# Eight taps of a 31-tap depthwise convolution moved from VectorE to GpSimd, and its channel sums from TensorE to VectorE

### Which function is being tuned?

```python
def conv_module(a, b, conv_w, conv_b, ln_w, ln_b):
    u = a * jax.nn.sigmoid(b)
    y = lax.conv_general_dilated(
        u, conv_w[:, None, :], window_strides=(1,), padding=[(CONV_WIDTH - 1, 0)],
        dimension_numbers=("NWC", "WIO", "NWC"), feature_group_count=CONV_CH) + conv_b
    yf = y.astype(jnp.float32)
    mu = jnp.mean(yf, axis=-1, keepdims=True)
    var = jnp.mean(jnp.square(yf - mu), axis=-1, keepdims=True)
    yn = (yf - mu) * lax.rsqrt(var + EPS) * ln_w + ln_b
    return jax.nn.silu(yn)
...
    merged = jnp.concatenate([y_conv, y_ret], axis=-1).astype(h.dtype)
    return merged @ w_out
```

### Which lines change?

GpSimd computes a partial sum `c_part` of taps 23 to 30 for channel groups 2 and 3: eight multiplications and seven additions of 128x512, right after it has built its tables. VectorE leaves those 16 taps out and adds `c_part` once. VectorE also adds the four channel groups together before each of the two channel sums, so that TensorE sums one group in place of four. The sum for the mean stands ahead of the fourth value slab, and the slab's split (`lo(26)`) behind VectorE's sum; the low parts of the values stand behind the sum of the squares; ScalarE squares ahead of copying the values. The row spread stands after the first half of output slab 28 in place of ahead of it. The pieces of taps between the splits get one or two taps fewer.

```diff
@@ -124,6 +124,7 @@
 
 
 TAPS_FIRST = 9
+TAPS_TAIL = 8
 OUT1_ORDER = (2, 3, 0, 1)
 C3_COLS = [(5 + w) * HALF + 256 * j for j in range(2) for w in (1, 2)] + [5 * HALF, 5 * HALF + 256]
 SB_START = I_ZV + 1
@@ -203,7 +204,7 @@
         xn0 = cursor[0]
         xn = new("xn", [P, TB, D])
         gain = new("gain", [P, D])
-        r_row = new("r_row", [P, 2, S])
+        r_row = c_prod = new("r_row", [P, 2, S])
         diag = new("diag", [P, TB, P])
         cols = new("cols", [P, COLS])
         cols_g, cols_a, cols_b = cols[:, 0:COLS_G], cols[:, COLS_G:COLS_G + ROWS_A], cols[:, COLS_G + ROWS_A:COLS]
@@ -250,6 +251,7 @@
         qkr = at("qkr", [P, TB, HALF], kv0 + 3 * D)
         ry_sq = at("ry_sq", [P, TB, HALF], kv0 + 3 * D)
         c_sq = at("c_sq", [P, 4, S], t0)
+        c_part = at("c_part", [P, 2, S], m1)
         c_out = at("c_out", [P, 4, S], t0)
 
 
@@ -364,7 +366,7 @@
         ret_s, dec_ready, s_dec_ready, ret_pv = sem("ret_s"), sem("dec_ready"), sem("s_dec_ready"), sem("ret_pv")
         ry_centred, ry_squared, ry_ready, ry_t = sem("ry_centred"), sem("ry_squared"), sem("ry_ready"), sem("ry_t")
         ret_hi, ret_lo = sem("ret_hi"), sem("ret_lo")
-        conv_step = sem("conv_step")
+        conv_step, conv_tail, c_summed = sem("conv_step"), sem("conv_tail"), sem("c_summed")
         conv_mean, conv_centred = sem("conv_mean"), sem("conv_centred")
         conv_squared, conv_var, conv_normed = sem("conv_squared"), sem("conv_var"), sem("conv_normed")
         conv_out, conv_hi, conv_lo = sem("conv_out"), sem("conv_hi"), sem("conv_lo")
@@ -585,6 +587,18 @@
             pool.tensor_copy(dist[:, S:S + P], dist[:, 0:P]).then_inc(dist_set, 1)
 
             pool.wait_ge(dist_set, 1)
+            pool.wait_ge(cols_loaded, 16)
+            pool.wait_ge(u_ready, 2)
+            for k in range(CONV_W - TAPS_TAIL, CONV_W):
+                first = k == CONV_W - TAPS_TAIL
+                taps = cols_b[:, 4 * k + 2:4 * k + 4].unsqueeze(2).broadcast_to([P, 2, S])
+                after(pool.tensor_tensor(c_part[:, :, :] if first else c_prod[:, :, :], u_pad[:, 2:4, k:k + S], taps, ALU.mult))
+                if not first:
+                    ins = pool.tensor_tensor(c_part[:, :, :], c_part[:, :, :], c_prod[:, :, :], ALU.add)
+                    if k < CONV_W - 1:
+                        after(ins)
+            ins.then_inc(conv_tail, 1)
+            pool.wait_ge(conv_tail, 1)
             pool.wait_ge(s_dec_ready, RET_HEADS)
             load_gain(G_F)
             pool.dma_start(ln_g[:, :], a["sgu_ln_g_2"].squeeze(0).partition_broadcast(P)).then_inc(sgu_loaded, 16)
@@ -961,30 +975,26 @@
             keys(I_K2 + 3, 1, m2_t)
             ret_transpose()
             pe.wait_ge(s_dec_ready, RET_HEADS)
-            for j in range(4):
+            for j in range(3):
                 values_slab(I_V2 + j, j, m2_t)
 
             pe.wait_ge(const_ready, 3)
-            pe.wait_ge(conv_step, 4 * CONV_W)
+            pe.wait_ge(c_summed, 1)
             pe.wait_ge(ret_lo, 1)
+            pe.matmul(feat(3)[:, 0:S], ones[:, :], c_part[:, 0, :], start=True, stop=True).then_inc(conv_mean, 1)
+            values_slab(I_V2 + 3, 3, m2_t)
             pe.wait_ge(k2_lo, 4)
-            for tb in range(TB):
-                for c in range(4):
-                    mm = pe.matmul(feat(3 - 2 * tb)[:, 0:P], ones[:, :], c_acc[:, c, tb * P:(tb + 1) * P], start=c == 0, stop=c == 3)
-                mm.then_inc(conv_mean, 1)
-
-            pe.wait_ge(ret_lo, 1)
             pe.wait_ge(v2_lo, 2)
             form_b_rows(I_OUT1, 2 * OUT1_ORDER[0], x_t, (0,), True, False)
-            pe.wait_ge(conv_squared, 2)
+            pe.wait_ge(c_summed, 2)
             for tb in range(TB):
-                for c in range(4):
-                    mm = pe.matmul(feat(0)[:, tb:tb + 1], c_sq[:, c, tb * P:(tb + 1) * P], ones[:, 0:1], start=c == 0, stop=c == 3)
+                mm = pe.matmul(feat(0)[:, tb:tb + 1], c_part[:, 0, tb * P:(tb + 1) * P], ones[:, 0:1], start=True, stop=True)
             mm.then_inc(conv_var, 1)
             pe.wait_ge(v2_lo, 4)
             form_b_rows(I_OUT1, 2 * OUT1_ORDER[0], x_t, (1,), True, False).then_inc(slab_used, 1)
+            form_b_rows(I_OUT1 + 1, 2 * OUT1_ORDER[1], x_t, (0, 1), False, False, kks=(0,))
             spread(ROW_CONV, feat(2))
-            form_b_rows(I_OUT1 + 1, 2 * OUT1_ORDER[1], x_t, (0, 1), False, False).then_inc(slab_used, 1)
+            form_b_rows(I_OUT1 + 1, 2 * OUT1_ORDER[1], x_t, (0, 1), False, False, kks=(1,)).then_inc(slab_used, 1)
             pe.wait_ge(conv_lo, 1)
             for j in (2, 3):
                 mm = form_b_rows(I_OUT1 + j, 2 * OUT1_ORDER[j], x_t, (0,), False, j == 3)
@@ -1394,7 +1404,6 @@
             act.activation(k_split[0][0][:, :, :], kT[:, :, :], ACT.Copy).then_inc(k1_hi, 1)
             hi(27)
             hi(28)
-            values(1, I_V2 + 3)
 
             def conv_square(tb):
                 t = slice(tb * P, (tb + 1) * P)
@@ -1403,6 +1412,7 @@
 
             conv_square(0)
             conv_square(1)
+            values(1, I_V2 + 3)
             hi(29)
             hi(30)
             for tb in range(TB):
@@ -1847,7 +1857,7 @@
             done = [0]
             order = [(k, c) for k in range(TAPS_FIRST) for c in (0, 1)]
             for k in range(CONV_W):
-                order += [(k, 2), (k, 3)] + [(k + TAPS_FIRST, c) for c in (0, 1) if k + TAPS_FIRST < CONV_W]
+                order += [(k, c) for c in (2, 3) if k < CONV_W - TAPS_TAIL] + [(k + TAPS_FIRST, c) for c in (0, 1) if k + TAPS_FIRST < CONV_W]
             order = [(k, c, order.index((k - 1, c)) if k else None) for k, c in order]
 
             def conv(n):
@@ -1896,7 +1906,7 @@
             lo(9)
             memory_split_lo(N_MEM, mem_h, mem_l, range(4, KD))
             lo(10)
-            conv(16)
+            conv(14)
 
             def ret_decay(hd):
                 dve.wait_ge(ret_s, hd + 1)
@@ -1939,7 +1949,7 @@
                 ret_decay(2 * j)
                 ret_decay(2 * j + 1)
                 lo(18 + j)
-                conv((11, 10, 10, 9)[j])
+                conv((10, 10, 10, 9)[j])
             k_lo(0)
             dve.wait_ge(ret_pv, RET_HEADS)
             heads = [feat(2 + tb).rearrange("p (g e) -> p g e", e=RET_DV) for tb in range(TB)]
@@ -1965,7 +1975,7 @@
             lo(23)
             k_lo(2)
             lo(24)
-            conv(10)
+            conv(9)
             k_lo(3)
             for f in range(4):
                 dve.wait_ge(ret_hi, 2 + f - f % 2)
@@ -1974,17 +1984,27 @@
                                                xh[:, 4 + f, :].bitcast(F32), ALU.mult, ALU.subtract)
             ins.then_inc(ret_lo, 1)
             lo(25)
-            conv(9)
+            conv(len(order))
+            dve.wait_ge(conv_step, len(order))
+            dve.wait_ge(conv_tail, 1)
+            after(dve.tensor_tensor(c_acc[:, 2:4, :], c_acc[:, 2:4, :], c_part[:, :, :], ALU.add))
+
+            def channel_sum(x):
+
+                after(dve.tensor_tensor(c_part[:, :, :], x[:, 0:2, :], x[:, 2:4, :], ALU.add))
+                dve.tensor_tensor(c_part[:, 0, :], c_part[:, 0, :], c_part[:, 1, :], ALU.add).then_inc(c_summed, 1)
+
+            channel_sum(c_acc)
             lo(26)
-            conv(len(order))
             lo(27)
-            value_rests(1, v2_lo)
-
+            dve.wait_ge(conv_mean, 1)
             for tb in range(TB):
                 t = slice(tb * P, (tb + 1) * P)
-                dve.wait_ge(conv_mean, tb + 1)
-                dve.scalar_tensor_tensor(c_acc[:, :, t], feat(3 - 2 * tb)[:, 0:P].unsqueeze(1).broadcast_to([P, 4, P]), -1.0 / HALF,
+                dve.scalar_tensor_tensor(c_acc[:, :, t], feat(3)[:, t].unsqueeze(1).broadcast_to([P, 4, P]), -1.0 / HALF,
                                          c_acc[:, :, t], ALU.mult, ALU.add).then_inc(conv_centred, 1)
+            dve.wait_ge(conv_squared, 2)
+            channel_sum(c_sq)
+            value_rests(1, v2_lo)
             lo(28)
             dve.wait_ge(conv_var, 1)
             after(dve.tensor_scalar(nv, feat(0)[:, 0:TB], 1.0 / HALF, EPS, ALU.mult, ALU.add))
```

### Where does the old version spend its time?

One profiled execution on the slowest core, in us unless ns is written; L12 is line 12 of the kernel. 1 busy time (PEld: TensorE's weight loads), 2 busy tenths in 40 slices (PEclk: granted clock), 3 DMA queues, 4 the chain that ended last, 5 costly groups with the idle time before them and its releaser, 6 DMA issues.

```text
span 910.9 us, 12836 instructions
## 1 busy us (share of the span) xinstructions
PE 901.4 (99%) x5160; PEld 787.4 (86%) x5160; DVE 661.6 (73%) x920; ACT 504.2 (55%) x584; POOL 24.3 (3%) x69
## 2 busy tenths in 40 slices
PE   9999999999999999999999999999999999999997
PEld 8888998889888888888888988888899888888886
DVE  5799999987577666656967996646686676565665
ACT  6796435655555444445656757744464654544444
POOL 1600010000000000000000000000000000000000
PEclk9999999999999999999999999999999999999999
DMA  9746555454355666654755455455453456666551
GB/s 353 253 159 223 183 199 185 139 185 140 92 186 186 195 199 197 190 185 153 238 188 183 159 166 183 152 175 187 173 185 103 144 183 191 196 193 197 189 185 47
DMA packets 101280, 164.38 MB, mean 180 GB/s; under 512 B 2736, under 2 KB 71088, under 8 KB 101104
## 3 DMA queue, kind: packets, MB, share of 16 engines
q1 hardware_dynamic: 100528, 161.71, 54.2%
q0 software_dynamic: 560, 1.84, 0.7%
q10 hardware_dynamic: 144, 0.16, 0.1%
HBM read 162.65 MB, written 1.05 MB: 180 GB/s over the span
## 4 chain that ended last, share of the span: by engine, by line
PE 92%; DVE 5%; DMA 2%; ACT 1%; issue 1%; SPq 0%; DVEq 0%; ACTq 0%
PE ps L609 20%; PE ps L611 19%; PE ps L610 19%; PE ps L646 18%; PE ps L650 9%; DVE w_lo L1719 1%; DVE c_acc L1865 1%; DMA w_ring<-in_w_in 1%; PE ps L737 1%; DMA head_raw<-in_head 1%; PE ps L857 0%; ACT w_hi L1227 0%; PE ps L774 0%; DVE mem_l L1734 0%; PE ps L826 0%
## 5 line engine op out<-in xcount | busy, mean ns | idle before, releaser
L1719 DVE TENSOR_TENSOR w_lo<-w_ring,w_hi 128x2048 fp32r<-128x2048 f32 x146 | 333.4, 2288 | 114.2 <-ACT w_hi L1227 113.2
L1227 ACT ACTIVATE w_hi<-w_ring 128x2048 fp32r<-128x2048 f32 x146 | 278.6, 1911 | 88.3 <-DMA w_ring<-in_w_in 27.3
L646 PE MATMUL ps<-xx,w_hi 128*128 128x512 f32 x720 | 171.8, 391 | 0.3
L646 PEld LDWEIGHTS ps<-xx,w_hi 128*128 128x128 f32 x720 | 133.3, 188 | 27.4 <-issue 0.7
L609 PE MATMUL ps<-w_hi,xx 128*128 128x512 f32 x304 | 120.2, 395 | 0.0
L611 PE MATMUL ps<-w_hi,xx 128*128 128x512 f32 x304 | 118.6, 390 | 0.0
L610 PE MATMUL ps<-w_lo,xx 128*128 128x512 f32 x304 | 118.5, 390 | 0.0
L650 PEld LDWEIGHTS ps<-xx,w_lo 128*128 128x128 f32 x720 | 92.3, 191 | 3.5
L650 PE MATMUL ps<-xx,w_lo 128*128 128x256 f32 x720 | 93.4, 283 | 0.0
L609 PE MATMUL ps<-w_hi,ff_h 128*128 128x512 f32 (+1 forms) x218 | 84.7, 389 | 0.0
L610 PE MATMUL ps<-w_lo,ff_h 128*128 128x512 f32 (+1 forms) x218 | 84.6, 388 | 0.0
(11 more groups left out here) (339 smaller groups left out, 1335.9 us busy)
## 6 DMA issues: line engine op xcount, KB each, us to landing
w_ring<-in_w_in SPq DMA_DIRECT2D x34, 1024.0 KB, 5.1
w_ring<-in_mlp_up_w SPq DMA_DIRECT2D x16, 1024.0 KB, 5.6
w_ring<-in_mlp_down_w SPq DMA_DIRECT2D x16, 1024.0 KB, 4.9
w_ring<-in_w_gate_ffn SPq DMA_DIRECT2D x11, 1024.0 KB, 5.3
w_ring<-in_w_up_ffn SPq DMA_DIRECT2D x11, 1024.0 KB, 5.3
w_ring<-in_w_down_ffn SPq DMA_DIRECT2D x11, 1024.0 KB, 4.9
w_ring<-in_xkv_w SPq DMA_DIRECT2D x8, 1024.0 KB, 5.4
w_ring<-in_w_out SPq DMA_DIRECT2D x8, 1024.0 KB, 4.8
```

What stands on the lines that cost most here:

```text
L646: pe.matmul(feat(bank + b), wh[:, k, b * P:(b + 1) * P], xx[:, k, :, :].rearrange("p e t -> p (e t)"), start=k == 0, stop=False)
L1227: act.activation(w_hi[:, s, :], w_ring[:, s, :], ACT.Copy).then_inc(hi_done, 1)
L1719: dve.tensor_tensor(w_lo[:, s, :], w_ring[:, s, :], w_hi[:, s, :].bitcast(F32), ALU.subtract).then_inc(lo_done, 1)
```

### How fast was the old version?

| what | value |
|---|---|
| measured time, median of 3 | 913.5 us (912.68 to 914.12) |
| profiled execution, span from first to last instruction | 910.9 us (no separate time is recorded for it) |
| TensorE busy | 901.4 us (99%) |
| VectorE busy | 661.6 us (73%) |
| ScalarE busy | 504.2 us (55%) |
| GpSimd busy | 24.3 us (3%) |
| slab splits on VectorE (L1719) | 146, 333.4 us |
| convolution taps on VectorE (L1865) | 120, 49.3 us |
| one GpSimd addition of 128x128 (L583, at 46.61 us) | 0.56 us |
| mean granted TensorE clock | 0.999 |

### What was predicted before the run?

TensorE was taken to bound the kernel from about 48 to 185 us, VectorE keeping pace. Savings of 4.1 us, less 1.5, 0.4 and 1.0 us, gave about 1.2 us less: 912.3 us, between 910.3 and 915.0 us.

### Faster or slower?

Slower: a run takes 1.1% more time than it did.

The kernel after took 923.22 us (median of four runs, 922.6 to 924.91) against 913.24 us before (median of four, too; the 913.5 us of the table before is that of three of them): ratio 1.0106, with a 95% interval of 1.0094 to 1.0118. It is 10 us slower, outside the range that was given (910.3 to 915.0 us). Its profiled execution took 923.33 us, with a span of 921.6 us.

A forecast was written before the change was run, and what follows sets the result against it.

The forecast's parts named there:

- GpSimd's work beside VectorE: From 48 to about 100 us, fifteen GpSimd operations slow VectorE's taps, adding 1.0 us of TensorE wait.
- the strongest way to slower: Every tap and split beside GpSimd stretches 12%; slabs at 71, 84, 155 us at least 2 us late; end near 915 us.
- Moving the channel sums: Fewer TensorE passes for mean and variance: 1.95 and 1.84 us fall to some 0.5 us each, 2.8 us saved.
- The wait behind the row spread: With the spread inside output slab 28, TensorE should wait 1.5 us for the low part of the convolution.
- that for the low parts of the values: Value rests, now behind the squares, should cost TensorE about 0.4 us more.
- The two taps less ahead of the slab of 71 us: VectorE has two taps fewer before this slab, so 0.8 us of TensorE's wait there could come back.
- The wait of 0.46 us at 160.75 us: TensorE's wait there for a slab's low part from VectorE should go, saving 0.46 us.
- The forecast without the GpSimd term: Savings of 4.1 us less the later waits of 1.5 and 0.4 us leave 2.2 us less.
- GpSimd's operations of 128x512: Fifteen operations estimated at 2.2 us each, from 0.56 us for one of 128x128, running from 48 to about 100 us.

### Why was the prediction wrong?

**The main cause.** The change lost 10 us because GpSimd's fifteen operations, which read SBUF and calculate, and VectorE's operations with two SBUF inputs exclude each other, in a stretch (48 to 80 us) where TensorE can start a weight slab only once VectorE has split it and VectorE has no time to spare. Without those fifteen operations, and with all the rest of the change, the kernel took 912.03 us in place of 923.22 us. By their traces VectorE comes 11.2 us earlier to the split that it otherwise reaches at 80 us, and TensorE needs 11.3 us less from 46 us to the last addition of this stage's output, at 204 us. Fifteen like them, on tiles of their own, made the kernel before 14.5 us slower, seven made it 6.0 us slower, and forty that only write made it no slower (914.16 against 913.97 us).

**The term that was mis-sized.** The prediction gave 1.0 us of TensorE's wait to GpSimd's work beside VectorE, and showed no working for this number. It measured some 11 us. Two steps of it failed:

- It took the slowing from eight taps that ran beside four short operations of GpSimd, 3.65 us against 3.25 us, as if it were a rate of 12%. The rows show a lock: each of GpSimd's operations keeps an operation of VectorE with two SBUF inputs out for what is left of it. In the kernel after, from 43.61 us to the split of slab 11, that adds 1.6 us to eight taps, 2.6 us to three slab splits, 0.6 us to a small product, 4.6 us to the six rotary operations and 1.8 us to four taps: 11.2 us in all, 0.75 us for each of the fifteen. The trace before had the lock in plain sight, in the other direction: an operation of GpSimd on 128x2 elements took 2.12 us in place of 0.2 to 0.3 us while a slab split ran, and ended 0.05 us behind it. The prediction's rows left these out:

```profile
38.15 2.31 DVE L1719 TENSOR_TENSOR w_lo<-w_ring,w_hi 128x2048 fp32r<-128x2048 f32 x1 [3.74 <-ACT w_hi L1227]
38.39 2.12 POOL L556 TENSOR_TENSOR pt<-pt,pv 128x2 f32<-128x2 f32 x1
```

- Even the strongest way to slower that it named let every tap and split stretch by 12%, and ended near 915 us, 8 us short.

The Trainium skill, SBUF — State Buffer, section on who interferes with whom, states this as a rule: "A DVE instruction with two SBUF inputs contends with a GpSimd instruction that reads SBUF, not with one that only writes it", and the second of them waits until the first ends. The runs agree: a multiplication of 0.68 us with two SBUF inputs took 1.78 us beside reading operations and 0.68 us beside memsets, and four operations with one of their two inputs in PSUM took 1.65 us beside either.

**What held.** Moving the channel sums was sized nearly right. For TensorE, 2.8 us of matmuls less were forecast; the weight loads of the two sums over the channels, 1.99 us each before, take 0.42 and 0.64 us, 2.9 us less. The wait behind the row spread (the convolution's inverse root laid along a row), which was moved, was forecast as 1.5 us and is 1.84 us; that for the low parts of the values as 0.4 us and is 0.47 us without GpSimd's operations (0.65 us with them). The two taps less ahead of the slab of 71 us (slab 11) bring their 0.8 us: without GpSimd's operations VectorE goes from the start of the split at 38.15 us (40.60 us there) to the start of slab 11's split in 30.0 us, against 30.8 us before, and TensorE's wait of 0.87 us there is gone. The wait of 0.46 us at 160.75 us is gone too. The forecast without the GpSimd term was 2.2 us less than before, and with GpSimd's operations left out 2.1 us less was measured (ratio 0.9977, interval 0.9964 to 0.9989, so 1.0 to 3.3 us); by the traces TensorE takes 1.8 us less from about 46 us to the last addition of this stage's output. So this part stands, with 16 taps that nobody makes.

**What was wrong besides.** GpSimd's operations of 128x512 were put at 2.2 us each, by size from one of 128x128 with 0.56 us. The shortest multiplication took 1.10 us and the shortest addition 1.27 us, about half of that; with their waits the fifteen ran for 26.5 us, from 48.5 to 75.0 us. The forecast had them end at about 100 us, though fifteen times 2.2 us is 33 us and ends at 81 us. The 0.56 us was taken beside VectorE's taps; how much of it was waiting is not shown.

**What stays open.** VectorE saved 16 taps, and the run without GpSimd's operations leaves them out of the output. So how much the new order and the shorter channel sums bring with all taps on VectorE was not measured. What the eight taps would cost on GpSimd at another time, behind 190 us, or on another engine, was not tried. With fifteen multiplications added the loss was 14.5 us (interval 13.3 to 16.9 us): VectorE was 12.9 us late at slab 11, and TensorE, whose granted clock was 0.50 from 87 to 90 us behind a wait of 4.36 us, lost 1.2 us more. Whether GpSimd's reading or its calculating is what counts, no run separates: the memsets do neither.

### What carries over to other kernels?

Work moved from VectorE to GpSimd isn't free beside operations of VectorE with two SBUF inputs. Before moving it, list those in the stretch. Here each GpSimd operation cost VectorE 0.75 to 0.86 us, about two thirds of the 1.10 to 1.30 us that the shortest of its kind took. An instruction that takes three times its usual length in a trace can be a wait in disguise, even on an engine that doesn't matter: ask what ran beside it, and whether the wait can go the other way. A change made of two parts should be forecast and run as two: here GpSimd's taps cost 11 us, and the rest was worth 2 us.

### What did the runs show of the hardware?

- A slab split of VectorE (128x2048, two SBUF inputs) and an operation of GpSimd on 128x512 waited for each other in both directions: GpSimd's 1.1 us became 2.97 us behind a split of 2.28 us, and the split became 3.38 us behind GpSimd.
- The first to start didn't always win: GpSimd's cast began at 43.42 us, the split at 43.61 us, and the split took its usual 2.28 us while the cast took 2.73 us. By the Trainium skill, SBUF — State Buffer, section on the two separate sides, whichever starts first gets the shared ports for its whole length; by the start times of the trace, which are rough for GpSimd, this row does not agree.
- A small product of 128x8 on VectorE took 0.15 us before and 0.78 us in the kernel after: its wait is what was left of GpSimd's operation (to 56.59 us), and not a share of its own length.
- Beside the memsets one thing on VectorE did stretch: two operations with one SBUF input (L1870) took 1.03 us together in place of 0.73 us. It cost nothing that the timing shows.
- The granted clock of TensorE was 0.57 in the stretch of 56 to 60 us of the kernel after, a mean of the two levels 1.2 and 2.4 GHz, after 2.2 us without a weight load; it stayed 1.00 there before. As VectorE was the later of the two then, it cost nothing of its own that these runs show. With fifteen multiplications added to the kernel before, a wait of 4.36 us at slab 11 was followed by a granted clock of 0.50 (the level of 1.2 GHz) from 87 to 90 us, at a time when TensorE set the pace, and it cost 1.2 us.
